# Expert weights read with the contraction index laid partition-major

## The edit

The contraction index is dealt out in another order, for the weights and for the rows that multiply them. For gate and up, partition `p` holds the indices `8p` to `8p + 7`; for down, in each half of 512, partition `p` holds `4p` to `4p + 3`. A gate or down piece (two blocks of 1024 columns) is then two neighbouring rows of the weight matrix in each partition, 8 KB in a run, where it was two runs of 4 KB. An up piece (four blocks of 512 columns) stays in runs of 2 KB. So that the sums match, the transposes take every eighth column of `xg` and every fourth of a half of `hrow`, where they took 128 neighbouring columns. The matmuls, their number and their order stay.

```diff
                     for k in range(2 * N_PIECE):
                         m, q = k % N_PIECE // 4, k % 4
-                        w = a[("w_gate", "w_up", "w_down")[m]][0].rearrange("e (c p) n -> p e c n", p=P)
+                        w = a[("w_gate", "w_up", "w_down")[m]][0]
+                        w = (w.rearrange("e (p c) n -> p e c n", c=KC) if m < 2 else
+                             w.rearrange("e (q p c) n -> p e q c n", q=2, p=P)[:, :, q // 2])
                         if m == 1:
                             chunks, columns = slice(4 * (q % 2), 4 * (q % 2) + 4), slice(512 * (q // 2), 512 * (q // 2) + 512)
                         else:
-                            chunks, columns = slice(2 * q, 2 * q + 2), slice(0, D)
+                            chunks, columns = slice(2 * (q % 2 if m == 2 else q), 2 * (q % 2 if m == 2 else q) + 2), slice(0, D)
...
             def transpose_rows(u, landed_rows):
                 pe.wait_ge(rows_in[u], landed_rows)
                 for c in range(KC):
-                    last = tr(ps[6 + c // 4][:, (c % 4) * CAP:(c % 4 + 1) * CAP], xg[0:CAP, u, c * P:(c + 1) * P], CAP)
+                    last = tr(ps[6 + c // 4][:, (c % 4) * CAP:(c % 4 + 1) * CAP],
+                              xg[0:CAP, u, :].rearrange("t (p c) -> t c p", c=KC)[:, c, :], CAP)
                 last.then_inc(ex_psum, 1)
...
                 for c in range(4):
-                    last = tr(ps[q][:, c * CAP:(c + 1) * CAP], hrow[0:CAP, (4 * q + c) * P:(4 * q + c + 1) * P], CAP)
+                    last = tr(ps[q][:, c * CAP:(c + 1) * CAP],
+                              hrow[0:CAP, 512 * q:512 * q + 512].rearrange("t (p c) -> t c p", c=4)[:, c, :], CAP)
                 last.then_inc(hT_psum2, 1)
```

## The program it belongs to

```python
def expert_block(args):              # xb: rows of the tokens sent to expert e
    xb, e = args
    g = xb @ w_gate[e] + b_gate[e]   # (rows, 1024) @ (1024, 1024)
    u = xb @ w_up[e] + b_up[e]
    g = jnp.minimum(g, SWIGLU_LIMIT)
    u = jnp.clip(u, -SWIGLU_LIMIT, SWIGLU_LIMIT)
    h = (u + 1) * (g * jax.nn.sigmoid(SWIGLU_ALPHA * g))
    return h @ w_down[e] + b_down[e]
```

## The kernel as it stood

| | |
|---|---|
| time, median of 3 (lowest to highest) | 1789.86 us (1787.96 to 1796.04) |
| span of the profiled execution | 1777.6 us |
| TensorE, VectorE, ScalarE busy | 90%, 76%, 59% of the span |
| chain that ended last | TensorE 76%, DMA 10%, VectorE 5% |
| DMA, whole span | 463.51 MB, mean 261 GB/s |
| weight queue between 600 and 1700 us | 122,628 packets, 358.45 MB, 91.7% of 16 engines |
| issue to landing of a 1 MB piece, median | gate 7.4 us, up 5.2 us, down 7.1 us |

### Its profile

The page is one execution under the profiler, slowest core; times in us unless marked ns, Lnnn a source line. Parts: engine busy times, 40 slices in busy tenths (PEclk is TensorE's granted clock), DMA queues, the critical chain, the costliest instruction groups (busy, mean ns, idle before and its releaser), DMA issues.

```text
span 1777.6 us, 22637 instructions
## 1 busy us (share of the span) xinstructions
PE 1603.4 (90%) x7434; PEld 1111.2 (63%) x7434; DVE 1342.5 (76%) x1550; ACT 1049.6 (59%) x945; POOL 150.0 (8%) x157
## 2 busy tenths in 40 slices
PE   2998967889399999999999999999999999999980
PEld 2996535654266666666666666666666666666650
DVE  5310453433489889999999999898889989899987
ACT  3332123332277777777777677776767777676761
POOL 1000001000100010000010000010000000100003
PEclk9998575569699999999999999999999999999995
DMA  7523021011289999999999999999899999999956
GB/s 246 113 82 129 1 53 37 1 57 48 102 289 338 335 333 349 336 351 341 344 349 335 338 343 348 333 345 324 311 333 338 346 341 343 323 343 347 346 218 242
DMA packets 168887, 463.51 MB, mean 261 GB/s; under 512 B 14396, under 2 KB 28352, under 8 KB 168064
## 3 DMA queue, kind: packets, MB, share of 16 engines
q1 hardware_dynamic: 149664, 430.11, 68.0%
q10 hardware_dynamic: 11800, 15.96, 3.4%
q0 software_dynamic: 7392, 17.05, 2.9%
HBM read 451.50 MB, written 21.26 MB: 266 GB/s over the span
## 4 chain that ended last, share of the span: by engine, by line
PE 76%; DMA 10%; DVE 5%; issue 3%; ACT 3%; DVEq 2%; ACTq 1%; POOLq 0%; POOL 0%; SPq 0%
PE ps L1428 71%; DMA reg_a<-xhat_rows,slot_tok 8%; PE ps L1431 5%; ACT ring_r L862 1%; DVEq L1325 1%; DVE reg_z L1406 1%; DMA reg_p<-in_w_in 0%; DMA out_p_n<-reg_x 0%; DVE reg_z L1409 0%; DVE reg_b L1366 0%; DVE reg_z L1419 0%; DMA reg_x<-in_x_prompt 0%; DVE reg_w L1257 0%; DVEq L1405 0%; DMA ring<-moe_rows 0%
## 5 line engine op out<-in xcount | busy, mean ns | idle before, releaser
L1428 PE MATMUL ps<-ring_r,reg_z_r 128*96 128x512 f32 x4608 | 1109.9, 397 | 0.0
L1428 PEld LDWEIGHTS ps<-ring_r,reg_z_r 128*96 128x96 f32 x4608 | 735.4, 162 | 340.6 <-issue 39.9
L386 DVE TENSOR_TENSOR ring_r<-ring,ring_r 128x2048 fp32r<-128x2048 f32 x387 | 872.4, 2285 | 59.7 <-ACT ring_r L862 57.4
L862 ACT ACTIVATE ring_r<-ring 128x2048 fp32r<-128x2048 f32 x387 | 741.5, 1917 | 230.0 <-PE ps L1428 229.3
L542 POOL DMA_INDIRECT reg_a<-xhat_rows,slot_tok x33 | 81.6, 2474 | 505.6 <-DVE slot_dst L1327 505.6
L882 ACT ACTIVATE reg_z_r<-ps 128x384 fp32r<-128x384 f32 x130 | 59.1, 480 | 101.3 <-PE ps L1431 101.1
L1428 PE MATMUL ps<-reg_a_r,ring_r 128*128 128x260 f32 x576 | 106.5, 284 | 0.0
L1333 DVE TENSOR_TENSOR reg_z_r<-ps,reg_z_r 128x384 fp32r<-128x384 f32 x130 | 68.7, 548 | 36.1 <-ACT reg_z_r L882 36.1
L550 POOL DMA_INDIRECT moe_rows<-reg_a,slot_dst x33 | 31.5, 954 | 740.1 <-ACT reg_a L876 740.1
L1428 PEld LDWEIGHTS ps<-reg_a_r,ring_r 128*128 128x128 f32 x576 | 89.7, 188 | 1.0 <-issue 0.9
L1428 PE MATMUL ps<-ring,reg_a 128*128 128x512 f32 (+1 forms) x160 | 77.3, 642 | 1.9 <-DVE reg_a L1075 1.0
(11 more groups left out here) (285 smaller groups left out, 1198.8 us busy)
## 6 DMA issues: line engine op xcount, KB each, us to landing
ring<-in_w_gate SPq DMA_DIRECT2D x131, 1024.0 KB, 7.4
ring<-in_w_up SPq DMA_DIRECT2D x128, 1024.0 KB, 5.2
ring<-in_w_down SPq DMA_DIRECT2D x128, 1024.0 KB, 7.1
ring<-in_w_in SPq DMA_DIRECT2D x9, 1024.0 KB, 13.5
ring<-moe_rows SPq DMA_DIRECT2D x4, 2048.0 KB, 15.2
ring<-in_w_out SPq DMA_DIRECT2D x4, 1024.0 KB, 4.9
reg_x<-in_x_prompt SPq DMA_DIRECT2D x4, 512.0 KB, 4.6
reg_x<-in_x_prompt ACTq DMA_DIRECT2D x4, 512.0 KB, 4.0
```

Of the source, the lines that this page charges most:

```text
L386: return eng.tensor_tensor(rest_r(k), w, rounded_r(k).bitcast(F32), ALU.subtract)
L862: act.activation(rounded_r(k), ring[:, slot_of(k), :], ACT.Copy).then_inc(hi_ready, 1)
L1428: return pe.matmul(out, lhsT, rhs, start=start, stop=stop, skip_group_check=True)
```

## Timing with the edit

The change made the kernel slower, by 2%. The runs of before scatter by 0.7% here and by 2.4% in nineteen later runs, those of after by 1.4%; a cause for that comes out of the experiments. The ratios take fast runs alone, those within 1.5% of the fastest of their kernel, and the medians take every run, so a ratio is not always the quotient of the medians beside it.

The account below looks back on a forecast made before the run. The prediction took TensorE to bound the expert stage, with the DMA engines close behind. Minus 11 us of returned waits and clock plus 6 us for strided transposes gave minus 5 us, so 1785 us, between 1764 and 1818 us.

Parts of the forecast that it names:

- That TensorE sets the end, with the DMA engines close behind: Expert stage: TensorE busy 159.79 of 160 us in one stretch, 155.22 in the worst; DMA share 0.92 to 0.97.
- That the DMA engines would be less full with three quarters of the packets: Weight reads per expert: 4096 packets become 3072, bytes unchanged, so the DMA engines should be somewhat less full.
- That TensorE's waits for gathered rows and the clock lost behind them are time to be had, 22 us: Expert stage: 12.8 us waiting for gathered rows, 4.8 us lost in the worst stretch, 4.7 us for its lower clock.
- the bad stretch: TensorE's worst 160 us window in the expert stage: busy 155.22 us, clock at 0.97, 4.8 us and 4.7 us lost.
- That the change would return half of that, 11 us: Expert stage: half of the 22 us TensorE loses to waits and clock comes back, about 11 us.
- That the strided transposes cost 6 us: Transposes of x and h on TensorE's path: strided reads add a tenth of their 62 us, 6 us.
- the loads of 62 us: Transposes of h and x: 1.95 us of TensorE per expert, all on the path, 62 us over 32 experts.
- The two ways to a slower time that the prediction named: Strided loads taking twice as long, about 1840 us; gathered rows queuing behind 8 KB packets, about 1815 us; slower overall 0.30.
- strided loads at up to 62 us: Transposes on TensorE: strided loads take twice as long, up to 62 us less the 11 returned, about 1840 us.
- a gather that lands 1 us later at 32 us: Gathered rows queue behind 8 KB packets: 1 us later for each of 32 experts, 32 us, about 1815 us.
- the range that ended at 1818 us: Whole kernel: forecast 1785 us, between 1764 and 1818 us.

Follow-up runs that it names:

- The two parts measured alone: Against the kernel before: only the transposes strided, weights read as before, 1809.13 us, ratio 1.0145; only the weights in the new layout, old transposes, 1804.14 us, ratio 1.0077.

## Review

### Why the prediction was wrong

The main cause of the 2% is twofold. The strided transposes cost about 12 us: with the gathered rows transposed later, so that TensorE never waits for them, the changed kernel took 1789.4 us, and 1777.5 us with the old transposes put back. The rest, some 24 us by the ratios and good only to about 12 us, is TensorE waiting longer for gathered token rows and running at half clock (1.2 of 2.4 GHz) after some of these waits. The fewer, larger packets gave nothing back.

- **That TensorE sets the end, with the DMA engines close behind: right.** The prediction said that a piece landing earlier only waits for TensorE. With the up pieces alone in the new order, up landed after 6.4 us instead of 5.2 us and the kernel was not slower (a median of 1775.6 us against 1796.5 us; the ratio's interval ends at 1.002). Such pieces had room.

- **That the DMA engines would be less full with three quarters of the packets: wrong in effect.** The weight queue's share of 16 engines over 1100 us is 91.7% for 358.45 MB before and 88.9% for 348.75 MB after. That is 0.917 x 1100 x 16 / 358.45 = 45.0 us of engine time per MB before and 44.9 us after: 26% fewer packets, the same time for the bytes. In these traces an 8 KB packet took 355 ns on average, two of 4 KB 366 ns; those 3% were lost again on the up packets of 2 KB, which took 98 ns in the new order where they took 93 ns.

- **That TensorE's waits for gathered rows and the clock lost behind them are time to be had, 22 us: right in kind, in size by luck.** In the kernel before TensorE asks for the rows 9.0 us after their gather is issued, and the gathers landed after 6.4 to 11.1 us, so 13 of 32 came late. When the transposes were moved so that TensorE asked 4.5 us later, no rows were late, no half clock was left in the expert stage, and the kernel took 1775.9 us against 1797.2 us, 21 us less. But the sum of 22 us counts 4.8 us twice: the idle time of the bad stretch, 1200 to 1360 us, is three of the waits for rows that its 12.8 us hold already (engine, line, releaser, total us, times, longest).

```profile
PE ps L1431 <- DMA reg_a<-xhat_rows,slot_tok: 4.8, 3, 2.0
```

The gain, too, is made up of other parts. The profiled executions of the two kernels are only 3.3 us apart (spans of 1777.6 and 1774.3 us), because TensorE then waited 19.2 us for VectorE where it had waited 14.3 us for rows. The 21 us are against runs that took longer than the profiled one from which the 22 us were read.

- **That the change would return half of that, 11 us: wrong, and in sign.** This is the step that failed most: no row tied fewer packets to earlier rows. In the traces the waits for rows went from 14.3 to 22.3 us, in 13 waits and then 14, and the time at half clock from 13.7 to 30.7 us. By the ratios, late rows cost the kernel before 1 minus 0.9887, 1.1%, and the changed kernel 1.0201 minus 0.9955, 2.5%; the difference, 1.3% or some 24 us, is good to about 12 us, as both kernels scatter. The new layout alone, with the old transposes (so that its sums pair other indices), was 8 us slower by the medians and 14 us by its ratio (1.0077) while rows could be late, and 1.6 us slower than its like once they could not. So the layout costs time almost only through the rows. The two parts measured alone add up to 20 to 26 us, less than the 36 us (ratio) to 41 us (medians) of the whole; how much of the difference is scatter is not shown.

- **That the strided transposes cost 6 us: right in kind, sized too small.** The prediction took a tenth on the loads of 62 us. One load went from 140 to 205 ns and more, by 45 to 50%. On the timeline the eight blocks of x took 1.09 us instead of 0.87 and each four of h 0.68 instead of 0.54, 0.5 us per expert, 16 us for 32. With late rows out of the way they cost 1789.4 minus 1777.5, 11.9 us, as 4 us of the 16 lay under TensorE's wait for VectorE. The Trainium skill, in "SBUF — State Buffer", section "Door 1: The DMA port swizzle", says that SBUF has cache lines of 16 bytes and that an access crossing to a new line pays a penalty, with a stride of four fp32 values still free. The first half agrees with the 205 ns at a stride of eight values; the second does not, as the loads at a stride of four took 209 ns, and for weight loads the measurement decides.

- **The two ways to a slower time that the prediction named each came in part, and the forecast put them aside.** It had priced strided loads at up to 62 us; they cost 12 us. It had priced a gather that lands 1 us later at 32 us; the waits grew, though the median gather landed only 0.3 us later (8.8 us, then 9.1 us). Together they gave 41 us, outside the range that ended at 1818 us.

What stays open is why the gate and down reads make the waits longer. The traces show a difference in spread: the landing times of the 32 gathers have a standard deviation of 1.4 to 1.8 us in the five kernels with 8 KB reads, and of 0.9 to 1.3 us in the five with 4 KB reads. With TensorE asking after some 9 us, near the middle of the landings, a wider spread means longer waits: the longest was 2.5 to 2.6 us with 8 KB reads and 1.8 to 2.2 us with 4 KB reads. The spread is not all of it. With 4 KB packets from the addresses of the new layout, the gathers landed later on average, 9.9 us where it was 8.9 us before, and the waits were the longest in sum, 30.8 us, at a time 0.6% over before. The latest landing tells nothing: it was 11.7 us also in the kernel before with the transposes of the rows moved later. The Trainium skill, in "DMA: Bandwidth & Descriptors", section "Queues, rings and completion order", says that a DMA engine takes turns between queues and finishes a packet of several descriptors before it switches. By that the weight queue's turn grows with the size of its reads; the wider spread agrees with it, the sum of the waits does not show it. No run here tells why the average moves.

### What to carry to other kernels

When TensorE waits for a small transfer that shares the engines with a full weight stream, move the point of use, not the stream: some 4 us of distance were worth 21 us here and brought the scatter of the runs from over 1% to 0.1%, even though TensorE then waited 19.2 us for VectorE instead. A layout that makes DMA runs longer is paid for where the layout is undone; price the strided reads of every transpose on the path before counting packets, and count packets only after checking that time per byte depends on them. Where an experiment scatters, take the source of the scatter out first and then compare: with the rows transposed later, four to twelve runs of each kernel separated the 12 us of the strided loads from the 1.6 us of the layout.

### What the runs showed of the hardware

- A weight load of 96 partitions and 128 fp32 columns took 140 ns from neighbouring columns, 209 ns at a stride of 16 bytes and 204 ns at one of 32 bytes.
- Halving the number of packets for two thirds of the weights (4 KB to 8 KB) left the DMA engine time per MB where it was, 45.0 and 44.9 us: an 8 KB packet took 355 ns on average, two of 4 KB 366 ns.
- A wait of 2.27 us on a TensorE that had been busy was followed by a stretch at 1.2 GHz in which twelve matmuls took 5.43 us instead of 3.01 us, and the DMA engines, with no slots to fill, fell to 39 GB/s. In seven traces with such waits all 36 stretches at half clock in the expert stage began during one or right after one; in the three kernels without waits for rows there was no half clock in that stage.
- A gather of token rows beside the full weight stream landed 6.4 to 12.0 us after its issue, with a spread (standard deviation) of 1.4 to 1.8 us beside 8 KB reads and 0.9 to 1.3 us beside 4 KB reads.
